# Five small changes between the last weight stream and the expert gather of an eight-core kernel

## The edit

The block sums of the later key blocks are added up on VectorE (`later_blocks`), so that each block takes at most two matmuls; the mLSTM rows are turned and multiplied with the first four units of `w_out` before the stick-breaking rows are ready; the square root for the mLSTM heads goes ahead of the copies of the values; the cross softmax runs by pair of heads in two banks, and its division moves to the copy of the output; the first search decodes its first eight experts before it looks for the other eight; the gates' scale moves out of the search to the first batch of its group. Two runs of filler matmuls go from 9 to none and from 10 to 6.

```diff
@@ -268,6 +268,9 @@
+        def later_blocks(b):
+            return stL[:, b, :] if b == TT - 1 else stT[:, b, :]
@@ -1440,10 +1443,20 @@
                 bank = PS[R_BANK[b]]
-                for b2 in range(b, TT):
-                    mm = nc.tensor.matmul(bank[:, :], C("negtri" if b2 == b else "negones"), stL[:, b2, :], start=(b2 == b), stop=(b2 == TT - 1))
+                mm = nc.tensor.matmul(bank[:, :], C("negtri"), stL[:, b, :], start=True, stop=(b == TT - 1))
+                if b < TT - 1:
+                    if b < TT - 2:
+                        pe.wait_ge(st_L, TT + TT - 2 - b)
+                    mm = nc.tensor.matmul(bank[:, :], C("negones"), later_blocks(b + 1), start=False, stop=True)
                 mm.then_inc(st_r, 1)
             pe_n_pass(pe, at, hT_hi, hT_lo, KD, 1)
+            def turn_rows(r, bank):
+                for j in range(4):
+                    mm = nc.tensor.transpose(PS[bank][:, j * OWN:(j + 1) * OWN], mixed[r, j * P:(j + 1) * P], ident[r, r])
+                mm.then_inc(mx_turned, 1)
+            pe.wait_ge(mx_norm, 1)
+            turn_rows(slice(OWN, P), 3)
             pe.wait_ge(n_free, at.njob)
@@ -1451,11 +1464,17 @@
             mm.then_inc(st_o, 1)
-            pe_warm(pe, 9, w_lo[:, 0, 0:512], w_lo[:, 0, 0:P], 5)
-            pe.wait_ge(mx_norm, 2)
-            turn_halves(mixed, 3).then_inc(mx_turned, 1)
-            pe.wait_ge(mx_norm, 3)
-            pe_own_pair(pe, tp, lambda k: mixT[:, k, :], 4)
+            def mixed_rows(k):
+                if k == 0:
+                    pe.wait_ge(mx_norm, 2)
+                elif k == 3:
+                    pe.wait_ge(mx_norm, 3)
+                    turn_rows(slice(0, OWN), 0)
+                elif k == 4:
+                    pe.wait_ge(mx_norm, 4)
+            pe_own_pair(pe, tp, lambda k: mixT[:, k, :], 4, mixed_rows)
             pe_residual(pe, 1)
@@ -1534,10 +1553,10 @@
             nc.scalar.activation(stA[:, :, :], stA[:, :, :], ACT.Exp).then_inc(st_scalar, 1)
+            a.wait_ge(mx_ms, 1)
+            nc.scalar.activation(stat[OWN:P, 64:68], stat[OWN:P, 48:52], ACT.Sqrt).then_inc(mx_sd, 1)
             for nb, t in n_results(a, at, KD, 1):
                 nc.scalar.activation(sb_v[:, t, :], PS[4 + t][:, :], ACT.Copy).then_inc(n_free, 1)
-            a.wait_ge(mx_ms, 1)
-            nc.scalar.activation(stat[OWN:P, 64:68], stat[OWN:P, 48:52], ACT.Sqrt).then_inc(mx_sd, 1)
             a.wait_ge(st_o, 1)
@@ -1624,6 +1643,9 @@
                 nc.vector.tensor_tensor(per_head(stL[:, b, :]), per_head(stL[:, b, :]), strict(b), ALU.mult).then_inc(st_L, 1)
+            for b in range(TT - 2, 0, -1):
+                v.wait_ge(st_L, 2 * TT - 2 - b)
+                nc.vector.tensor_tensor(later_blocks(b), stL[:, b, :], later_blocks(b + 1), ALU.add).then_inc(st_L, 1)
@@ -1659,13 +1681,15 @@
+            def rows_in(nth, bank, k):
+                v.wait_ge(mx_turned, nth)
+                nc.vector.tensor_tensor(mixT[:, k:k + 4, :], PS[bank][:, 0:4 * OWN].rearrange("p (k t) -> p k t", t=OWN),
+                                        PR("head_gain", k, 4).unsqueeze(2).broadcast_to([P, 4, OWN]), ALU.mult).then_inc(mx_norm, 1)
             head_norm(1, ML_H, P, 0, slice(OWN, P), mixed[OWN:P, :])
+            rows_in(1, 3, 0)
             head_norm(2, SB_H, SB_D, 4, slice(0, OWN), PS[2][0:OWN, :])
-            v.wait_ge(mx_turned, 1)
-            for e in range(2):
-                k = 4 * (1 - e)
-                last = nc.vector.tensor_tensor(mixT[:, k:k + 4, :], turned_half(3, e), PR("head_gain", k, 4).unsqueeze(2).broadcast_to([P, 4, OWN]), ALU.mult)
-            last.then_inc(mx_norm, 1)
+            rows_in(2, 0, 4)
             dve_own_residual(v, 1, "w_out", 4, "xattn_norm")
@@ -1694,14 +1718,14 @@
                     pe.wait_ge(xa_qm_in, j // 2 + 1)
-                    mm = nc.tensor.matmul(PS[4][:, g * 256:(g + 1) * 256], xqm[:, j, g * P:(g + 1) * P], memT[:, j, :],
+                    mm = nc.tensor.matmul(PS[4 + g][:, 0:256], xqm[:, j, g * P:(g + 1) * P], memT[:, j, :],
                                           start=(j == 0), stop=(j == KD - 1))
-            mm.then_inc(xa_bank, 1)
-            pe_warm(pe, 10, w_lo[:, 0, 0:512], w_lo[:, 0, 0:P], 3)
-            pe.wait_ge(xa_soft, 2)
+                mm.then_inc(xa_bank, 1)
+            pe_warm(pe, 6, w_lo[:, 0, 0:512], w_lo[:, 0, 0:P], 3)
             for g in range(2):
+                pe.wait_ge(xa_exp, g + 1)
                 for m in range(MEM_T):
-                    mm = nc.tensor.transpose(PS[5][:, m * 256 + g * P:m * 256 + (g + 1) * P], xp[:, g, m * P:(m + 1) * P], ident)
+                    mm = nc.tensor.transpose(PS[7][:, m * 256 + g * P:m * 256 + (g + 1) * P], xp[:, g, m * P:(m + 1) * P], ident)
             mm.then_inc(xa_bank, 1)
@@ -1745,15 +1769,19 @@
                 nc.scalar.activation(xqn[:, g, 0:512], PS[4 + 2 * g][:, :], ACT.Copy).then_inc(xa_qn, 1)
-            a.wait_ge(xa_soft, 1)
             for g in range(2):
-                last = nc.scalar.activation(xp[:, g, :], PS[4][:, g * 256:(g + 1) * 256], ACT.Exp, bias=stat[:, 2 + g:3 + g], scale=XA_SCALE,
-                                            accum_out=stat[:, 4 + g:5 + g])
-            last.then_inc(xa_exp, 1)
-            a.wait_ge(xa_bank, 4)
-            nc.scalar.activation(xpT[:, :, :], PS[5][:, :].rearrange("p (m x) -> p m x", x=256), ACT.Copy).then_inc(xa_copied, 1)
-            rows_out("wv", 6)
+                a.wait_ge(xa_soft, g + 1)
+                nc.scalar.activation(xp[:, g, :], PS[4 + g][:, 0:256], ACT.Exp, bias=stat[:, 2 + g:3 + g], scale=XA_SCALE,
+                                     accum_out=stat[:, 4 + g:5 + g]).then_inc(xa_exp, 1)
             a.wait_ge(xa_bank, 5)
+            nc.scalar.activation(xpT[:, :, :], PS[7][:, :].rearrange("p (m x) -> p m x", x=256), ACT.Copy).then_inc(xa_copied, 1)
+            a.wait_ge(tail_used, TAIL_END["wv"])
+            a.wait_ge(xa_soft, 3)
+            for g in range(2):
+                c = slice(g * 256, (g + 1) * 256)
+                last = nc.scalar.activation(hNo[:, c], PS[6][:, c], ACT.Copy, scale=stat[:, 6 + g:7 + g])
+            last.then_inc(xa_copied, 1)
+            a.wait_ge(xa_bank, 6)
             for e in range(2):
@@ -1767,12 +1795,12 @@
                 nc.vector.tensor_copy(xqm[:, 2 * j:2 * j + 2, :], PS[j][:, :].rearrange("p (j x) -> p j x", x=256)).then_inc(xa_qm_in, 1)
-            v.wait_ge(xa_bank, 3)
-            ch.link(nc.vector.tensor_reduce(stat[:, 0:2], PS[4][:, :].rearrange("p (g m) -> p g m", m=256), AX_X, ALU.max))
-            nc.vector.tensor_scalar(stat[:, 2:4], stat[:, 0:2], -XA_SCALE, None, ALU.mult).then_inc(xa_soft, 1)
-            v.wait_ge(xa_exp, 1)
-            ch.link(nc.vector.reciprocal(stat[:, 6:8], stat[:, 4:6]))
-            nc.vector.tensor_tensor(xp[:, :, :], xp[:, :, :], stat[:, 6:8].unsqueeze(2).broadcast_to([P, 2, 256]), ALU.mult).then_inc(xa_soft, 1)
+            for g in range(2):
+                v.wait_ge(xa_bank, 3 + g)
+                ch.link(nc.vector.reduce_max(stat[:, g:g + 1], PS[4 + g][:, 0:256], AX_X))
+                nc.vector.tensor_scalar(stat[:, 2 + g:3 + g], stat[:, g:g + 1], -XA_SCALE, None, ALU.mult).then_inc(xa_soft, 1)
+            v.wait_ge(xa_exp, 2)
+            nc.vector.reciprocal(stat[:, 6:8], stat[:, 4:6]).then_inc(xa_soft, 1)
             for j in range(4):
@@ -1908,23 +1936,38 @@
                                             tv[:, 1, :].unsqueeze(1).broadcast_to([P, TOPK, TOPK]), ALU.add))
+            def decode(first, n, scratch):
+                r = slice(first, first + n)
+                nc.vector.tensor_single_scalar(ab[:, 0, r], pos[:, r], 4, ALU.logical_shift_right)
+                ch.link(nc.vector.tensor_single_scalar(ab[:, 1, r], pos[:, r], 15, ALU.bitwise_and))
+                ch.link(nc.vector.tensor_copy(abf[:, :, r], ab[:, :, r]))
+                eq = [x[:, 0:n * TOPK].rearrange("p (k a) -> p k a", a=TOPK) for x in scratch]
+                both(lambda e: nc.vector.tensor_tensor(eq[e], abf[:, e, r].unsqueeze(2).broadcast_to([P, n, TOPK]),
+                                                       iota16.unsqueeze(1).broadcast_to([P, n, TOPK]), ALU.is_equal))
+                both(lambda e: nc.vector.tensor_tensor(eq[e], eq[e], tif[:, e, :].unsqueeze(1).broadcast_to([P, n, TOPK]), ALU.mult))
+                both(lambda e: nc.vector.tensor_reduce(ij[:, e, r], eq[e], AX_X, ALU.add))
+                ch.link(nc.vector.scalar_tensor_tensor(out=ij[:, 0, r], in0=ij[:, 0, r], scalar=float(NKEY), in1=ij[:, 1, r], op0=ALU.mult, op1=ALU.add))
+                nc.vector.tensor_copy(experts[:, hl * TOPK + first:hl * TOPK + first + n], ij[:, 0, r]).then_inc(pr_idx, 1)
...
             ch.link(nc.vector.match_replace(crep[:, :], best[:, 0:8], cand[:, :], LOWEST))
+            if hl == 0:
+                decode(0, 8, (cand[:, 0:128], cand[:, 128:256]))
             ch.link(nc.vector.max(best[:, 8:16], crep[:, :]))
...
```

(21 more changed lines are left out.)

## The computation

```python
def second_block(x, mem, ...):
    x = x + parallel_mixer(rms_norm(x, mix_norm_g), w_in, ...)      # mLSTM heads ("memory rows") and stick-breaking heads
    x = x + memory_cross_attention(rms_norm(x, xattn_norm_g), rms_norm(mem, mem_norm_g), xattn_wq, xattn_wkv, xattn_wo)
    x = x + peer_ffn(rms_norm(x, ffn_norm_g), peer_wq, peer_subkeys, peer_u, peer_v)
    return rms_norm(x, final_norm_g)

# stick-breaking, per 128-query block
log_1m_beta = jnp.where(strict, jax.nn.log_sigmoid(-z), 0.0)
log_a = z + lax.cumsum(log_1m_beta, axis=3, reverse=True)           # sums over later keys
A = jnp.exp(jnp.where(strict, log_a, -jnp.inf))
# mixer's output: both kinds of heads, normalised by head, side by side
mixed = jnp.concatenate([merge_heads(h_m), merge_heads(h_s)], axis=-1)
return mixed @ w_out

# cross attention, 4 heads of 256, 256 memory tokens
p = jax.nn.softmax(jnp.einsum('bshd,bmhd->bhsm', q, k) * (XATTN_HEAD_DIM ** -0.5), axis=-1)
o = jnp.einsum('bhsm,bmhd->bshd', p, v)

# PEER: 8 heads, two halves of 128 keys each
s_top, i_top = lax.top_k(s, 16)
cand = s_top[:, :, 0, :, None] + s_top[:, :, 1, None, :]            # 16 x 16 candidates
best, pos = lax.top_k(cand.reshape(...), 16)
experts = take_along_axis(cand_idx, pos)                            # rows of u and v, 4 KB each
gates = softmax(best)
y = sum_e gelu(u[e] . x) * gates[e] * v[e]
```

## Where the time went without the edit

| what | value |
|---|---|
| time, median of 3 runs (lowest to highest) | 1728.49 us (1726.39 to 1734.85) |
| profiled execution, its own time | 1745.65 us |
| span in its profile (slowest core, core 1) | 1743.8 us |
| spans of the eight cores | 1715.5 to 1743.8 us |
| busy: TensorE / GpSimd / VectorE / ScalarE | 90% / 60% / 46% / 25% |
| chain that ended last | PE 77%, DVE 8%, DMA 8%, ACT 3%, POOL 2% |
| HBM read | 214.79 MB, mean 123 GB/s over the span |

### Its profile

The page is one execution under the profiler, slowest core; times in us unless marked ns, Lnnn a source line. Parts: engine busy times, 40 slices in busy tenths (PEclk is TensorE's granted clock), DMA queues, the critical chain, the costliest instruction groups (busy, mean ns, idle before and its releaser), DMA issues.

```text
span 1743.8 us, 16934 instructions; the slowest of 8 cores (1715.5 to 1743.8 us)
## 1 busy us (share of the span) xinstructions
PE 1575.8 (90%) x6691; PEld 1164.0 (67%) x6691; DVE 797.2 (46%) x1119; ACT 428.2 (25%) x751; POOL 1051.7 (60%) x545
## 2 busy tenths in 40 slices
PE   6999899999999999979999999999999998826555
PEld 5787777888888887855678888888866774501011
DVE  1077532445226632587336651566052531396443
ACT  3134441322002212136322220222052521111000
POOL 4666316568878885872158887888735520077662
PEclk8788788889999999989999999999999999965556
DMA  5222102223333332210034333333324269599997
GB/s 157 85 73 85 48 12 81 63 80 94 97 97 97 97 97 85 85 48 13 15 112 151 97 97 97 97 97 97 98 72 124 67 191 329 183 312 324 326 327 254
DMA packets 60287, 216.29 MB, mean 124 GB/s; under 512 B 7120, under 2 KB 8016, under 8 KB 59952
## 3 DMA queue, kind: packets, MB, share of 16 engines
q1 hardware_dynamic: 38880, 141.58, 26.6%
q0 software_dynamic: 18432, 67.12, 11.8%
q10 hardware_dynamic: 2896, 6.52, 1.2%
HBM read 214.79 MB, written 0.26 MB: 123 GB/s over the span
## 4 chain that ended last, share of the span: by engine, by line
PE 77%; DVE 8%; DMA 8%; ACT 3%; POOL 2%; issue 2%; POOLq 0%; DVEq 0%; ACTq 0%
PE bank L381 34%; PE bank L422 29%; PE bank L1293 2%; PE bank L1033 2%; DMA hT_hi_spent<-in_peer_u,ro_experts 2%; DMA X<-in_peer_u,ro_experts 1%; DMA XN<-in_peer_u,ro_experts 1%; DMA expert_rows_a<-in_peer_v,ro_experts 1%; DMA w_hi_spent<-in_peer_v,ro_experts 1%; PE bank L1140 1%; PE bank L1804 1%; DVE hT_lo L490 1%; DVE XN L525 1%; DVE at_probs L1076 1%; PE bank L472 1%
## 5 line engine op out<-in xcount | busy, mean ns | idle before, releaser
L2055 POOL TENSOR_TENSOR w_hi<-w_raw,zero 128x1024 fp32r<-128x1024 f32 x202 | 387.4, 1918 | 479.3 <-PE bank L422 278.7
L2057 POOL TENSOR_TENSOR w_lo<-w_raw,w_hi 128x1024 fp32r<-128x1024 f32 x202 | 506.9, 2509 | 15.9
L381 PE MATMUL bank<-hT_hi,w_hi 128*128 128x512 f32 x848 | 339.9, 401 | 2.1 <-DVE hT_lo L490 2.1
L381 PE MATMUL bank<-hT_lo,w_hi 128*128 128x512 f32 x848 | 338.9, 400 | 0.0
L381 PE MATMUL bank<-hT_hi,w_lo 128*128 128x512 f32 x848 | 338.7, 399 | 0.0
L381 PEld LDWEIGHTS bank<-hT_hi,w_hi 128*128 128x128 f32 x848 | 165.3, 195 | 38.6 <-issue 3.0
L381 PEld LDWEIGHTS bank<-hT_hi,w_lo 128*128 128x128 f32 x848 | 165.4, 195 | 34.1
L381 PEld LDWEIGHTS bank<-hT_lo,w_hi 128*128 128x128 f32 x848 | 165.4, 195 | 34.1 <-issue 0.2
L422 PE MATMUL bank<-w_hi,hT_hi 128*128 128x512 f32 x416 | 172.9, 416 | 1.4 <-DVE hT_lo L1082 1.4
L422 PE MATMUL bank<-w_lo,hT_hi 128*128 128x512 f32 x416 | 171.2, 411 | 0.0
L422 PE MATMUL bank<-w_hi,hT_lo 128*128 128x512 f32 x416 | 170.8, 411 | 0.0
(11 more groups left out here) (408 smaller groups left out, 2018.9 us busy)
## 6 DMA issues: line engine op xcount, KB each, us to landing
w_raw<-in_weights SPq DMA_DIRECT2D x202, 512.0 KB, 4.0
tail_ring<-in_tail_weights SPq DMA_DIRECT2D x27, 512.0 KB, 8.6
hT_hi_spent<-in_tail_weights SPq DMA_DIRECT2D x10, 512.0 KB, 12.5
hT_lo_spent<-in_tail_weights SPq DMA_DIRECT2D x10, 512.0 KB, 12.5
w_raw<-in_tail_weights SPq DMA_DIRECT2D x9, 512.0 KB, 9.0
w_hi_spent<-in_tail_weights SPq DMA_DIRECT2D x7, 512.0 KB, 12.5
w_lo_spent<-in_tail_weights SPq DMA_DIRECT2D x5, 512.0 KB, 12.9
X<-in_x ACTq DMA_DIRECT2D x4, 512.0 KB, 9.5
```

Of the source, the lines that this page charges most:

```text
L381: mm = nc.tensor.matmul(bank[:, 0:n], w[:, s, k * P:(k + 1) * P], h[:, k, 0:n], start=(k == 0 and i == 0), stop=(k == KD - 1 and i == 2))
L2055: nc.gpsimd.tensor_tensor(w_hi[:, s, :], w_raw[:, s, :], zeros, ALU.add).then_inc(w_hi_done, 1)
L2057: nc.gpsimd.tensor_tensor(w_lo[:, s, :], w_raw[:, s, :], w_hi[:, s, :].bitcast(F32), ALU.subtract).then_inc(w_split, 1)
```

## On the chip

The edit saved 0.67% of the run time.

| | before | after |
|---|---|---|
| median | 1731.08 us | 1719.64 us |
| ratio of after to before | | 0.9933, 95% interval 0.9915 to 0.9951 |
| profiled execution: its own time, span of the slowest core | 1745.65, 1743.8 us | 1714.88, 1713.1 us |
| spans of the eight cores | 1715.5 to 1743.8 us | 1706.8 to 1713.1 us |
| busy: PE / POOL / DVE / ACT | 90 / 60 / 46 / 25% | 90 / 62 / 48 / 25% |

The kernel is 0.67% faster, 11.6 us of 1731 (8.5 to 14.7). Runs of this kernel in which one die's clock fell are left out of the ratio but are in the medians. So what follows compares steps, from one fixed instruction to the next, core by core.

The account below looks back on a forecast made before the run. From the first gather on the 16 DMA engines set the pace at 325 GB/s; 2.6, 3.8, 1.4 and 1.9 us off the chain before it sum to 9.7 us of 1728.5: predicted 1719 us, between 1713 and 1726.

Parts of the forecast that it names:

- The block sums on VectorE: Block sums: seven matmuls remain of ten (8.78 us), two additions fall into VectorE's idle time; 2.6 us less.
- The memory rows ahead of the others: Stick-breaking values to output product: three units run in the 4.28 us gap, a fourth behind the new transposes; 3.8 us off.
- The cross softmax by pair of heads: Maximum to memory product: 4.27 us becomes about 2.6, the scale in two later copies gives back 0.25; 1.4 us less.
- The first eight experts decoded first: First search, ahead of the first gather: early decoding skips about 1.1 us, half-width passes save about 0.8; 1.9 us less.
- What shortens the chain ahead of the first gather moves the end by as much: Serial chain up to the first gather: any time saved there, 9.7 us in sum, reaches the kernel's end in full.
- What speeds VectorE behind the first gather moves nothing: Behind the first gather: faster VectorE work, such as searches not waiting for the gates' scale, gains nothing.
- the way to end slower: Gaps losing fillers: clock halves, 20 us of matmuls take 40, kernel about 1739 us; chance of over 0.5% slower 0.04.

Follow-up runs that it names:

- the mixer parts alone: The kernel before with block sums added up on VectorE and memory rows turned and multiplied ahead, without the nine fillers; ratio 0.9984 (0.9922 to 1.0045).
- the softmax and search parts in and the mixer parts out: The change with block sums by ten matmuls, memory rows turned with the others and nine fillers put back; no ratio, profiled execution 1726.9 us.

## Review

### Why the prediction was right, and where it was not

**The main cause.** The kernel got faster because the serial chain ahead of the expert gather became 9.7 us shorter (122.33 us from the block sums to the first gather before, 112.61 after), and from the first gather on the DMA engines need a time that hardly depends on when it starts: 223.2 us on the mean when it was held back by 12.9 us, for 224.8. Measured: 11.6 us less, between 8.5 and 14.7; the prediction added up 9.7 us and said 1719 us, and the median was 1719.64 us. That the time was met within 1 us is partly luck: the kernel before measured 1728.5 us when the prediction was made and 1731.08 us beside the change, and in the profiled executions 8.0 of the 9.7 us reached the end, the gather's length on a core differing by more than that from execution to execution.

**The block sums on VectorE, said to give 2.6 us: 2.57.** Seven matmuls in place of ten, 6.28 us for 8.85. VectorE's two additions made no matmul wait; VectorE had been idle there.

**The memory rows ahead of the others, said to give 3.8 us: 3.70.** Three units of the output product, 2.7 us, run while the norm of the stick-breaking rows goes through ScalarE and VectorE. The other 1.0 us is what the turn costs less: four transposes of half the rows take 0.46 us for 0.67, and the fourth unit runs while VectorE copies the turned rows, where TensorE used to wait 0.85 us. The block sums and this part alone in the kernel before gave the same 6.28 and 11.67 us and left all later steps up to the first gather as they were.

**The cross softmax by pair of heads, said to give 1.4 us net: 1.55.** 4.31 us became 2.51, and the two scaled copies at its end cost 0.25 us (15.87 for 15.62). In the chain the six remaining fillers now stand right ahead of the transposes (1.39 us, then 0.45); whether fewer would give more was not tried.

**The first eight experts decoded first, said to give 1.9 us: 1.90.** Query rows to first gather went from 13.00 to 11.10 us, and with the decode in one piece it was 13.01 again. Both halves of the sum are in the timelines: from the second maximum to the start of the decode it was 1.08 us, now skipped, and from the start of the decode to the gather it is 3.35 us for 4.17.

**"What shortens the chain ahead of the first gather moves the end by as much": nearly.** With the first gather held back by 12.9 us, and nothing else altered, the kernel went from 0.9933 of the time before to 0.9992 (0.9965 to 1.0019), some 10 us, and first gather to end took 221.7 to 224.3 us, where the change's cores have 223.3 or more. From the first block sum to the end of the program the cores took 11.8 us longer on the mean than in the change. At the size of single parts, 2 to 4 us, whole times don't show it: the gather's length differs by more than that between dies and executions.

**"What speeds VectorE behind the first gather moves nothing": it held where VectorE ran without stalls, and is open where it stalled.** With the scale's wait put back in the searches the gather lasted 220.8 and 221.7 us on two cores without stalls, though the first dot product came 6 us later than in the change. But on one die of the change's profiled execution, cores 4 to 7, VectorE stood still for up to 9.9 us at a time within its searches. These are its waits on core 5, and below them the windows 40 to 60 us after the first gather on core 5 and on core 0, which has no such stalls:

```profile
DVE ro_top L1934 <- remote: 9.2, 1, 9.2
DVE ro_idxf L1936 <- remote: 3.0, 1, 3.0
DVE ro_idx L1935 <- remote: 2.4, 1, 2.4
DVE ro_idx L1932 <- remote: 2.4, 1, 2.4
DVE ro_top L1930 <- remote: 2.2, 1, 2.2
```

```profile
1522.20:1542.20 20.00, 11.84 (x40) 3.49 (x40) 19.82 (x44) 1.77 (x6) 13.56 (x12) 0.69 0.82 246
...
1525.20:1545.20 20.00, 11.16 (x24) 1.61 (x20) 16.31 (x56) 3.76 (x7) 15.59 (x15) 0.50 1.00 325
```

The first dot product came 41.4 us after the first gather instead of 21.7. By then the 16 buffers for rows of `u` were full, and the DMA engines moved 246 GB/s where core 0's moved 325: about 5 us of their work missing (20 us x 79/325). The gather lasted 229.9 us on core 5 and 223.5 on core 0. So a search chain that is late enough can lie on the path. It need not: on cores 6 and 7 the first dot product came 35.9 and 40.6 us after the first gather, and the gather lasted 224.1 and 224.2 us. Whether the 5.5 us that a search chain saves without the scale's waits (32.8 us from query rows to first dot product, 38.3 before) counts on such cores is not shown: before, with these waits and such stalls, cores 4 to 7 had gathers of 223.6 to 226.3 us, no longer than the change's 224.1 to 229.9. The change's ratio leaves room for it, 11.6 us measured for 9.7 in the steps, but also for none of it.

It is open, too, whether executions without a profile have these stalls at all. In all eight traces they come on the die on which part of the records of semaphore updates is missing from the first gather on (in the change 8204 to 8744 records on cores 4 to 7, 9525 to 9529 on cores 0 to 3). So the recording itself may have caused them; no run here tells.

**The fillers.** The prediction named their loss as the way to end slower, with 20 us of matmuls at half the clock. What the change does instead is to put real work where the nine fillers behind the value product stood: over that stretch the granted clock stays at 1.00. With the fillers alone taken out of the kernel before, it did fall to 0.50, for a few us, on seven of eight cores, and cost up to 3.0 us in the output product and 1.5 to 1.7 behind the softmax. That agrees with the Trainium skill, "TensorE: Matmul & The Clock Gate", section "What's actually happening": the lower clock is the resting state, and activity lifts it. So the fear was sound in kind, about four times too large in size (20 us for 3.0 + 1.7), and the reason that it didn't come true is the reordering, not that the fillers were useless: with the mixer parts alone, the nine fillers out and the units moved into their place, the step was 11.67 us on all eight cores.

**A cost that the prediction did not have.** From the output copy to the second residual, with the product with `wo` between them, untouched by the diff, it took 9.54 us instead of 7.85 on three cores of the change, the slowest among them, with the granted clock at 0.81 over the product (0.56 in its first 3.4 us, 0.96 behind). Over all traces, among cores with the full clock in the steps before and right behind, this happened on 9 of 24 where both the mixer and the softmax parts are in, and on none of 22 where one or both are missing. TensorE's pause ahead of the transposes for this product is 0.94 us where it was 0.70, but it is as long with the softmax and search parts in and the mixer parts out, where no core with the full clock lost time. What brings the fall was not tried; it takes 1.7 us of the gain on the cores that have it.

### What to carry to other kernels

Find the point from which a transfer sets the pace, and price a change by how far it moves that point: here four small pieces of a serial chain, each priced from one wait in the trace, were to shorten it by 9.7 us, and it became 9.72 us shorter. A filler that keeps TensorE's clock up is best replaced by the work that waits behind it; if it is only taken out, look at the granted clock of the next stretch. When one engine is said to be off the path, check its slack on every core, since the slowest core may be one where it has none.

### What the hardware showed that I had not expected

- VectorE's stalls during its searches. They came on cores 4 to 7 of the kernel before and of the change, on some or all of cores 0 to 3 in the six other executions, always on cores of one die, and always the die whose trace lacks part of its semaphore records. When the first two searches had ended before the first gather, the first dot product came 8.5 us behind it on all eight cores, and only the last search, in the middle of the gather, had such stalls, on cores 0 to 3 alone (6.2 us at the longest). So in these traces they appear only in searches that run some 10 us or more behind the first gather. What stands still, and whether it does so without the profiler, these traces do not show; they name a remote releaser or none.
- How short a pause can cost the clock in the middle of dense work: with the fillers gone TensorE paused for 2.78 us behind the value product, and on seven of eight cores the granted clock fell to 0.50 in that pause or within 3 us behind it, and the output product took longer; on the eighth, with the same pause, the clock stayed at 1.00, as it did in the change, with units of the output product in that gap.
- The gather's length, 219.2 to 233.4 us for the same 67.1 MB a core, varies more than any single part of the change is worth.
